# Hybrid decoder step on eight cores: six pairs of the convolution's layer norm move into the retention loop

## The diff under test

Pairs 10 to 15 are no longer normed ahead of the retention loop of `j == 0` but two at a time in its steps 0, 1 and 2: on DVE between the masking of the next step's scores and the step's own statistics, on ACT behind the eviction of the next step's turned keys. The four remaining swishes beside the v block come one behind each of the first four evictions of v. Since bank 7 is read until the last pair is normed, the loop's first three steps take their banks from the ring of seven, and from step 3 on from all eight. In the second tile the two reductions for the sampled tokens' layer norm, which stood behind the last pair, go behind step 1.

```diff
@@ TensorE
                 if u == 0:
                     s_rows(P + ("v", j), ("s", "v", j), (a_out, "s", "v", j), actS, ids=None if j else SEVEN)
+                ring["ids"] = ALL if j else SEVEN
                 kq(j, 0)
                 for c in range(NC):
+                    if c == 3:
+                        ring["ids"] = ALL
                     token_group("g", j, c, (a_out, *P, "g", j, c))
                     if c + 1 < NC:
                         kq(j, c + 1)
@@ ScalarE
                 for c in range(NC):
                     value(j, c)
                     if j == 0:
-                        for i in ((6, 7), (8, 9), (10, 11), (12, 13), (14, 15), (), (), ())[c]:
+                        for i in ((6,), (7,), (8,), (9,), (), (), (), ())[c]:
                             swish(i)
...
                     act.activation(t, PS[BANK[key]], AF.Silu).then_inc(a_out.s, a_out.hit(*key))
                     if c + 1 < NC:
                         key_turned(j, c + 1)
+                    if j == 0 and c < 3:
+                        for i in range(10 + 2 * c, 12 + 2 * c):
+                            swish(i)
                     for h in (2 * j, 2 * j + 1):
                         if c < NC - 1:
                             state_cast(c, h)
@@ VectorE
                 if j == 0:
-                    for i in range(6, 16):
+                    for i in range(6, 10):
                         normed(i)
-                    if u:
+                scored(j, 0)
+                for c in range(NC):
+                    if c + 1 < NC:
+                        scored(j, c + 1)
+                    if j == 0 and c < 3:
+                        for i in range(10 + 2 * c, 12 + 2 * c):
+                            normed(i)
+                    retained(j, c)
+                    if u and j == 0 and c == 1:
                         dve.tensor_reduce(st16[:, 0, :], yvs.rearrange("p g s -> p s g"), mybir.AxisListType.X, ALU.add)
                         dve.wait_ge(a_out.s, a_out.at("s", "yq"))
                         dve.tensor_reduce(st16[:, 1, :], yqs.rearrange("p g s -> p s g"), mybir.AxisListType.X,
                                           ALU.add).then_inc(d_out.s, d_out.hit("s", "lnsum"))
-                scored(j, 0)
-                for c in range(NC):
-                    if c + 1 < NC:
-                        scored(j, c + 1)
-                    retained(j, c)
                     if u and j == 0 and c == 2:
```

## The program it belongs to

```python
def _layer(x, pos, s_ret, conv_buf, mem_k, mem_v, ...):
    h = _rmsnorm(x, g_mix)
    proj = h @ w_in
    q, k, v, g, glu_in, q_xa, gate_logits = jnp.split(proj, SPLITS, axis=-1)
    qr = _rope(q, pos); kr = _rope(k, pos) * (RET_HEAD_DIM ** -0.5)
    o, s_new = _retention(qr, kr, v, s_ret, _log_gammas())       # per chunk of 128 tokens
    o = _standardize(o).reshape(B, L, D_RET) * ret_gn_g
    ret_out = o * jax.nn.silu(g)
    conv_out, buf_new = _conformer_conv(glu_in, conv_buf, ...)
    ...
def _retention(...):
    def step(s, qkv):
        scores = jnp.einsum('bhid,bhjd->bhij', qc, kc) * intra_decay[None]
        o = jnp.einsum('bhij,bhjv->bhiv', scores, vc) + jnp.einsum('bhid,bhdv->bhiv', qc, s) * q_decay
        s = s * chunk_decay + jnp.einsum('bhjd,bhjv->bhdv', kc * k_decay, vc)
        return s, o
def _conformer_conv(...):
    y = depthwise causal convolution of width 31, over u = a * sigmoid(gt)
    y = _standardize(y) * ln_g + ln_b            # layer norm over the channels
    y = jax.nn.silu(y) @ w_conv_out
```

## The kernel as it stood

| | |
|---|---|
| time, median of 3 executions | 1697.62 us (1695.5 to 1698.82) |
| the profiled execution's own time | 1713.96 us |
| its span, slowest core (core 1) | 1712.4 us |
| spans of the eight cores | 1670.3 to 1712.4 us |
| granted TensorE clock, mean of core 1 | 0.921 |
| PE busy | 1521.8 us, 89% |
| DVE busy | 830.5 us, 49% |
| ACT busy | 584.2 us, 34% |
| POOL busy | 589.2 us, 34% |
| chain that ended last | PE 68%, DMA 13%, DVE 6%, issue 5%, POOL 4%, ACT 3% |

### Its profile

How to read it: one execution, slowest core, us unless ns; L and a number is a source line. 1 busy time by engine, 2 the same in 40 slices (tenths; PEclk the granted TensorE clock), 3 DMA queues, 4 the chain that set the end, 5 groups by cost and what they waited for, 6 DMA issues and landing times.

```text
span 1712.4 us, 28746 instructions; the slowest of 8 cores (1670.3 to 1712.4 us)
## 1 busy us (share of the span) xinstructions
PE 1521.8 (89%) x9526; PEld 772.1 (45%) x9526; DVE 830.5 (49%) x1466; ACT 584.2 (34%) x958; POOL 589.2 (34%) x590
## 2 busy tenths in 40 slices
PE   3479898997999789998888899878989998999998
PEld 1245544444454344444444466434444544444443
DVE  2554575535262353443445545676554425344345
ACT  4112146454332144333245321265643213312112
POOL 2446435647064211100012557337572532000001
PEclk9699887889999878898999999989999999999999
DMA  9555734452387979898997844451627435644432
GB/s 229 98 105 90 125 70 81 74 93 57 50 149 152 182 186 200 168 184 169 176 197 181 200 119 93 82 109 18 113 35 144 73 51 123 109 65 64 72 50 105
DMA packets 168630, 198.59 MB, mean 116 GB/s; under 512 B 7662, under 2 KB 152302, under 8 KB 168314
## 3 DMA queue, kind: packets, MB, share of 16 engines
q0 software_dynamic: 92544, 106.31, 42.2%
q1 hardware_dynamic: 75946, 90.45, 17.7%
HBM read 265.68 MB, written 39.31 MB: 178 GB/s over the span
## 4 chain that ended last, share of the span: by engine, by line
PE 68%; DMA 13%; DVE 6%; issue 5%; POOL 4%; ACT 3%; DVEq 0%; POOLq 0%; SPq 0%; ACTq 0%
PE ps L461 58%; DMA wbuf<-w_in 4%; DMA S32s<-sret 3%; DMA srs<-S32s 3%; PE ps L738 3%; DMA xin<-xp 2%; DVE td L1692 1%; DVE hs L1450 1%; DVE td L1734 1%; PE ps L559 1%; PE ps L936 1%; ACT zp L1257 1%; POOL merged L2127 1%; POOL merged L2141 1%; PE ps L571 1%
## 5 line engine op out<-in xcount | busy, mean ns | idle before, releaser
L461 PE MATMUL ps<-actT,wbuf 128*128 128x512 bf16 x2304 | 559.9, 404 | 28.7 <-DMA wbuf<-w_in 22.8
L461 PEld LDWEIGHTS ps<-actT,wbuf 128*128 128x128 bf16 x2304 | 232.7, 103 | 327.1 <-issue 134.8
L461 PE MATMUL ps<-wbuf,actT 128*128 128x512 bf16 x1536 | 373.3, 396 | 7.6 <-DVE td L1734 3.2
L461 PE MATMUL ps<-wbuf,rT 128*128 128x512 bf16 x1024 | 236.2, 389 | 5.1 <-ACT e_s L1131 5.1
L461 PEld LDWEIGHTS ps<-wbuf,actT 128*128 128x128 bf16 x1536 | 152.6, 101 | 187.6 <-issue 64.4
L1932 DVE SCALAR_TENSOR_TENSOR rT<-ps,ta 128x512 bf16<-128x512 f32 x128 | 88.5, 692 | 183.1 <-ACT ta L1413 183.1
L461 PEld LDWEIGHTS ps<-wbuf,rT 128*128 128x128 bf16 x1024 | 99.4, 100 | 127.0 <-issue 27.2
L2059 POOL TENSOR_TENSOR Ab<-wtab,chant 128x1152 bf16<-128x1152 bf16 x64 | 133.6, 2121 | 56.5 <-PE ps L738 56.5
L1413 ACT ACTIVATE ta<-ps 128x512 f32<-128x512 f32 x128 | 76.4, 597 | 218.0 <-PE ps L461 216.9
L1952 DVE TENSOR_TENSOR merged<-ps,merged 128x512 f32<-128x512 f32 x128 | 88.2, 690 | 115.1 <-PE ps L461 113.6
L1692 DVE TENSOR_TENSOR td<-ps,cs 128x512 f32<-128x512 f32 x128 | 79.8, 683 | 26.8 <-PE ps L461 21.3
(11 more groups left out here) (236 smaller groups left out, 1957.9 us busy)
## 6 DMA issues: line engine op xcount, KB each, us to landing
wbuf<-w_in POOLq DMA_DIRECT2D x40, 1024.0 KB, 13.6
S32s<-sret SPq DMA_DIRECT2D x32, 512.0 KB, 6.6
srs<-S32s SPq DMA_DIRECT2D x32, 512.0 KB, 9.0
wbuf<-w_up POOLq DMA_DIRECT2D x16, 1024.0 KB, 14.9
wbuf<-w_dn POOLq DMA_DIRECT2D x16, 1024.0 KB, 10.4
xin<-xp SPq DMA_DIRECT2D x24, 512.0 KB, 9.3
Kb<-ck POOLq DMA_DIRECT2D x16, 512.0 KB, 12.2
Vb<-cv POOLq DMA_DIRECT2D x16, 512.0 KB, 13.4
```

Source lines behind the costliest of these rows:

```text
L461: ins = pe.matmul(out, lhsT(kc), rhs(kc), start=kc == 0, stop=kc == 7)
```

## Measured

The edit saved 0.91% of the run time.

The changed kernel takes 0.9909 of the time before (95% interval 0.9881 to 0.9938). On the 1698.22 us that the kernel before takes over all its runs this is about 1682.8 us, 15.4 us faster (10.5 to 20.2 us by the interval). The forecast was 1686.5 us.

A forecast was written before the change was run, and what follows sets the result against it. TensorE was held ahead of each first retention loop by late v evictions on ScalarE; 7.5 - 3 = 4.5 us and 12.5 - 5 = 7.5 us make 12 us, about 1 us lost to the clock: 1686.5 us, between 1680 and 1693.

The forecast's parts named there:

- The banks are held by rows of v that ScalarE evicts late: Ahead of each tile's first retention loop: TensorE stalls 6.0 and 11.0 us because v evictions queue behind swishes following VectorE's pairs.
- 0.5 us at each hand-over: In the first retention loops: hand-overs of the ring of seven banks cost about 0.5 us each.
- The start of the loop: At the turned keys, ScalarE having caught up: some 7.5 us gained in the first tile and 12.5 us in the second.
- The work in the loop's steps: Steps with two moved pairs: most of 2.8 us lands in VectorE's wait for GpSimd; each step grows perhaps 0.5 us.
- Step 0: First step of each loop: no statistics round trip has begun, so it gives back 1 us or so.
- The two reductions: Second tile's loop: the moved layer-norm reductions, 2.0 us on VectorE, are paid nearly whole.
- The join of bank 7: At the loop's step 3: no term of its own, only ring hand-overs of about 0.5 us each.
- Given back: Inside the loops: 3 us of the gain lost in the first tile and 5 us in the second, ring hand-overs included.
- The loss of 1 us to a lower clock: Where TensorE no longer rests, its clock falls and about 1 us of the gain is lost.
- The fall to the other side: Loop steps wait for delayed group norms: 17 and 2 us lost against 20 gained, lower clock, about 1701 us; slower: 0.05.
- The sum: Both tiles' stretches: 4.5 us and 7.5 us net, together 12 us gained.

## Looking back

### Why the prediction was right in its direction and size, and where its steps missed

**The cause of the gain.** The two stretches from the k block of the first half of the heads to the end of the first retention loop shrank from 86.3 to 79.7 us and from 87.1 to 78.5 us, together by 15.2 us, beside a gain of 15.4 us (10.5 to 20.2) in the kernel's time. TensorE had stood still there for 8.6 and 9.5 us, waiting for banks that held rows of v. The main cause is that ScalarE evicted v late, behind two swishes (the SiLU of a pair) of 1.09 us for each row: with only its swishes moved into the loop, and all else as before, the stretches shrank by 13.7 us. A second cause lay under it. The ring went from seven to eight banks in mid-count, so that the first turned keys took the bank of the fifth row of v in the first tile and of the last one in the second: with only the ring's change, and every eviction as late as before, the stretches shrank by 6.5 us. The gains overlap and do not add: with the swishes moved, the ring's change on top gave nothing (159.7 and 159.8 us for both stretches) until VectorE's pairs moved too (158.2 us).

**"The banks are held by rows of v that ScalarE evicts late" was right, but not the whole of it.** The prediction took the ring of seven as a cost only, 0.5 us at each hand-over, and let the whole stall go by ScalarE's work alone. With all the work moved but the jump kept, TensorE still waited 2.4 and 4.4 us for v, and only 7.9 of the 15.2 us were gained. That the stall went all but 1.6 us was luck as far as the prediction goes: the change kept seven banks because bank 7 was still read, and this took away a jump that the prediction did not see. In the trace before, the note `[10.99 <-ACT v_bf L1265]` (TensorE idle for 10.99 us until an eviction of v on ScalarE) names an engine and a tile but not which row's bank it was; that is found from the order in which banks are given out, and it could have been counted before.

**The start of the loop.** 7.5 and 12.5 us were forecast; the first output came 36.9 - 27.6 = 9.3 us and 38.0 - 25.9 = 12.1 us earlier. The first tile's term was too small: 6.0 us of stall were read from core 1, which ran at a clock of 0.81 in its v block and so reached the keys later; on a core at full clock the stall was 8.6 us.

**The work in the loop's steps.** The forecast had most of the 2.8 us of two pairs vanish in VectorE's wait for GpSimd, 0.5 us for each step left. It held, and better: the steps lasted 6.35 and 6.40 us against 6.21 us, 0.15 to 0.2 us for 2.8 us of work. Step 0 was to give back 1 us. The first norm came 6.5 and 6.7 us behind the first output instead of 5.9 and 5.6 us, 0.6 and 1.1 us more; but it came as late with only the ring changed and no pair in the loop, so this can't be put down to the pairs. Nor is step 0 without a wait to hide in, as the prediction had it: GpSimd issued a transfer of weights for 1.8 us there, just ahead of the statistics. The two reductions, which were to be paid nearly whole, cost their full 2.0 us (a step of 8.2 us).

**The join of bank 7**, where the ring has eight banks again from step 3 on, had no term but its share in the hand-overs of 0.5 us. It cost 1.8 us in the first tile (a step of 8.0 us; 0.5 to 3.2 us over the cores). With bank 7 first and the others in their order of filling the step was 6.2 us. In the second tile it cost 0.3 us on the median core and up to 1.5 us. Given back were in all 2.7 and 3.5 us, where 3 and 5 us were forecast.

**The loss of 1 us to a lower clock** is a term that no run shows: the undisturbed die had a mean granted clock of 0.953 before and 0.954 after, and both dies 0.954 after.

**The fall to the other side** would have needed the round trip of the statistics never to catch up. From step 3 or 4 on it ran at 6.21 us in both tiles, as before; the waits of TensorE for VectorE and ScalarE at the outputs (1.9 us at most) didn't set the pace. The forecast's own sum for that case, 17 + 2 us lost against 20 us gained, is still 1 us faster; what brought it to 1701 us was a lower clock that it did not price.

**What VectorE's move is worth.** With everything of the change but VectorE's part the stretches were 79.4 and 80.4 us, because the first scores were masked only behind the last pair. So of the 15.2 us VectorE's move gave 1.6 us. Together with the join in the order of filling (77.9 and 78.2 us) it is worth 3.7 us. With the jump kept it cost 5.8 us (159.7 to 165.5 us): the keys start no earlier by it, and the loop pays for the work. So what this part is worth hangs on the ring.

The sum was 12 us in the two stretches against 15.2 us measured: 1.4 us more at the loop's start, 1.8 us less given back. That the rest of the kernel passed the gain on agrees with the measured 15.4 us, and roughly with the 12.2 us by which the undisturbed dies got shorter, but it can't be shown on the traces, where the rest scatters by 24 us between cores.

### What to carry to other kernels

Work that isn't urgent should not stand in an in-order engine ahead of the evictions that free PSUM, and a loop whose pace is set by a round trip between engines has room for it: here 2.8 us of VectorE work cost 0.15 to 0.2 us a step. Work moved into such a loop pays only if the loop starts earlier by it: the same move gave 1.6 us with the ring in order and cost 5.8 us with the jump kept. Where a ring of buffers changes its length, turn it so that the order of filling goes on (the new buffer first); a modulo over a running count can jump to a buffer just filled, and here that cost more than the missing bank. When a wait names an engine, find out which instance holds the buffer before pricing the cure.

### What the runs showed of the hardware

TensorE's clock was lower behind these long waits. Stretches of core 4 before (us, then PE, PEld, DVE, ACT and POOL busy, granted clock, DMA share, GB/s):

```profile
241.00:251.00 10.00, 9.44 (x44) 4.02 (x42) 9.37 (x19) 6.14 (x13) 2.50 (x2) 1.00 0.19 53
261.00:265.00 4.00, 3.86 (x17) 1.55 (x16) 0.42 (x1) 2.11 (x7) 0.00 (x0) 0.56 0.57 151
1110.00:1114.00 4.00, 4.00 (x16) 1.80 (x15) 0.43 (x1) 0.70 (x2) 0.00 (x0) 0.50 0.58 133
```

Behind 8.6 and 9.5 us of waiting the granted clock was 0.56 and 0.50, the latter the lower of the two levels (1.2 GHz), and eight matmuls took 3.32 and 3.62 us instead of 1.89 us. In the changed kernel this moved to step 3: behind waits of 3.25 and 3.18 us the clock was 0.58 and 0.50 (276.6 to 279.8 and 1126.8 to 1130.4 us) and eight matmuls took 3.20 and 3.57 us, so a wait of 3.2 us cost some 1.5 us more than itself. The Trainium skill, "TensorE: Matmul & The Clock Gate", section "What's actually happening", has this as a clock gate that halves the array's clock when it has been idle; the traces agree, with the numbers above.

Seven banks in the right order beat eight in the wrong one by 6.5 us over two tiles. The Trainium skill, "Perfetto Trace Analysis", section "Matmul Optimizations", advises to use all eight PSUM banks; here eight with a jump in the order of reuse were slower than seven, and the eighth, joined in the order of filling at step 3, took its cost away (158.2 to 156.1 us for both stretches). No run here has eight banks in the right order from the loop's start.
